# Attention by pairs of heads, with the pool and Fourier products between them and the local mask as a product with the identity

**Trace summary.** The page is one execution under the profiler, slowest core; times in us unless marked ns, Lnnn a source line. Parts: engine busy times, 40 slices in busy tenths (PEclk is TensorE's granted clock), DMA queues, the critical chain, the costliest instruction groups (busy, mean ns, idle before and its releaser), DMA issues. The chain is left out here.

```text
span 3128.8 us, 51619 instructions
## 1 busy us (share of the span) xinstructions
PE 3008.4 (96%) x17532; PEld 2645.9 (85%) x17532; DVE 2349.3 (75%) x4923; ACT 1418.6 (45%) x2797; POOL 628.4 (20%) x556
## 2 busy tenths in 40 slices
PE   7899999999999999899999999999999999999999
PEld 5758877888778999778987899999789987999998
DVE  5577787877665687656978888788666888887887
ACT  5354334333446565565366433333565276333332
POOL 0000000000000000255253222222356071222221
PEclk7999999999989999899999999999999999999999
DMA  6105553446223555434617999999334609998996
GB/s 218 55 20 191 188 181 129 148 135 195 78 71 123 160 175 185 150 113 136 212 57 263 327 360 355 328 358 351 131 108 151 225 8 344 347 358 329 353 360 251
DMA packets 176411, 643.46 MB, mean 206 GB/s; under 512 B 20352, under 2 KB 20736, under 8 KB 175360
## 3 DMA queue, kind: packets, MB, share of 16 engines
q1 hardware_dynamic: 138672, 504.62, 46.7%
q0 software_dynamic: 36864, 134.23, 11.7%
q10 hardware_dynamic: 720, 2.71, 0.2%
HBM read 640.44 MB, written 1.05 MB: 205 GB/s over the span
## 5 line engine op out<-in xcount | busy, mean ns | idle before, releaser
L374 ACT ACTIVATE split<-ring 128x512 fp32r<-128x512 f32 (+1 forms) x644 | 397.4, 624 | 620.7 <-PE ps L258 585.8
L258 PE MATMUL ps<-hT,split 128*128 128x512 f32 (+1 forms) x3504 | 631.1, 341 | 6.4 <-DVEq L358 3.4
L258 PEld LDWEIGHTS ps<-hT,split 128*128 128x128 f32 x3504 | 545.8, 191 | 91.5 <-DVE hT L649 11.8
L383 POOL TENSOR_TENSOR split<-ring,split 128x512 fp32r<-128x512 f32 x184 | 243.2, 1332 | 1449.5 <-ACT split L374 1444.8
L2862 PE MATMUL ps<-h2F,gates 128*128 128x192 f32 x3008 | 519.1, 326 | 0.0
L2862 PEld LDWEIGHTS ps<-h2F,gates 128*128 128x128 f32 x3008 | 498.2, 190 | 14.7
L383 DVE TENSOR_TENSOR split<-ring,split 128x512 fp32r<-128x512 f32 (+1 forms) x460 | 307.5, 679 | 233.8 <-ACT split L374 231.8
L2937 ACT ACTIVATE split<-ring 128x512 fp32r<-128x512 f32 x504 | 316.4, 629 | 290.7 <-PE ps L2879 256.2
L2852 POOL DMA_INDIRECT gates<-peer_rows,row_at x256 | 264.9, 1035 | 785.4 <-DVE row_act L3008 426.4
L3001 DVE TENSOR_TENSOR split<-ring,split 128x512 fp32r<-128x512 f32 x504 | 341.6, 689 | 102.6 <-ACT split L2937 99.3
L2875 PE MATMUL ps<-split,chunk 128*128 128x512 f32 x512 | 226.8, 443 | 4.2 <-DVE chunk L2970 4.0
(11 more groups left out here) (396 smaller groups left out, 4646.0 us busy)
## 6 DMA issues: line engine op xcount, KB each, us to landing
ring<-peer_v SPq DMA_DIRECT2D x256, 512.0 KB, 6.0
gates<-peer_u SPq DMA_DIRECT2D x200, 512.0 KB, 7.1
ring<-w_up SPq DMA_DIRECT2D x88, 512.0 KB, 3.7
ring<-w_choose SPq DMA_DIRECT2D x88, 512.0 KB, 4.1
ring<-w_mixing SPq DMA_DIRECT2D x68, 512.0 KB, 3.6
ring<-w_merge SPq DMA_DIRECT2D x64, 512.0 KB, 4.0
ring<-w_down SPq DMA_DIRECT2D x44, 512.0 KB, 3.6
mix_row_ring<-w_mod SPq DMA_DIRECT2D x40, 512.0 KB, 3.6
```

Of the source, the lines that this page charges most:

```text
L258: ins = nc.tensor.matmul(out, lhsT(a), rhs(b), start=first and n == 0, stop=last and n == len(PASSES) - 1)
L374: self.nc.scalar.activation(self.split[:, self.half_slot(s), 0, cols], self.ring[:, self.slot(s), cols], ACT.Copy).then_inc(self.high_read ...
L383: (ops or self.nc.vector).tensor_tensor(self.split[:, self.half_slot(s), 1, cols], self.ring[:, self.slot(s), cols], self.split[:, self.ha ...
```

**Timings so far.**

| what | value |
|---|---|
| median of three runs | 3136.24 us |
| the profiled execution's own time | 3130.6 us |
| its span | 3128.8 us |
| PE busy | 3008.4 us (96%) |
| DVE busy | 2349.3 us (75%) |
| ACT busy | 1418.6 us (45%) |
| mean granted clock of TensorE | 0.974 |

**Computes.**

```python
s = q[b, h] @ k[h // 4].T * 64 ** -0.5             # latent queries: 256 latent + 256 context keys
s = where(abs(latent_key - query) <= 128, s, -1e30)  # latent keys only
m = maximum(s.max(), sink[h])                      # context queries see the 256 context keys, no mask
p = exp(s - m) / (exp(s - m).sum() + exp(sink[h] - m))
o[b, h] = p @ v[h // 4]
pooled = (windowed_mean(u) - u) @ pool_w * pool_scale   # windows 2, 4, 8, 16, 64 channels each
four = real(fft over 256 tokens and over 64 channels of f)
```

**Change tried.** Two heads that share a query chunk (rows 0 to 63 and 64 to 127) are taken together. Their score products alternate between the two halves of the rows, their weighing products between the two halves of the columns. The mask is added in PSUM by f32 products of the identity with the 128 columns of the mask that hold masked entries. VectorE takes the maximum of both heads out of PSUM in one instruction, ScalarE scales and takes the exponentials out of PSUM. Instead of normalising and transposing, TensorE multiplies the exponentials with a diagonal matrix of the inverse sums, which VectorE makes from the identity. One product of the pool and Fourier branches is made between two pairs, and their stage is gone; the two weight tiles of the merge are split halfway through. The query blocks of layer 0 are taken in turn, one of 512 keys and one of 256.

```diff
+def attention_stage(k, q_tokens, ahead, reload=()):
+
+
+    nc, keys, groups = k.nc, SEQ + CTX, len(POOL_WINDOWS)
+    blocks = [b for first in range(TB) for b in range(first, q_tokens // P, TB)]
+    pairs = [(b, c) for first in range(0, len(blocks), q_tokens // SEQ) for c in range(QC)
+             for b in blocks[first:first + q_tokens // SEQ]]
+    n = len(pairs)
...
+    def key_cols(u):
+        return slice(first_key(pairs[u][0]), keys)
+
+    def scores_of(u):
+        return k.ps[:, 2 * (u % 2):2 * (u % 2) + 2, :]
+
+    def exps_of(u):
+        return k.exps[:, 2 * (u % 2):2 * (u % 2) + 2, :]
+
+    def turned_of(u):
+        return k.probsT[:, 2 * (u % 2):2 * (u % 2) + 2, :]
+
+    def inverse_of(u):
+        return k.qkT[:, 3 + u % 2, 0:SEQ].rearrange("p (g t) -> p g t", g=2)
...
+                b, c = pairs[u]
                 if u >= 2:
-                    pe.wait_ge(masked, u - 1)
-                product(nc, k.ps[:, u % 2, first_key(b):keys],
-                        lambda p: k.qk_split[base:base + HD, p, 1 + h % QC, b * P:(b + 1) * P],
-                        lambda p: k.qk_split[base:base + HD, p, 0, first_key(b):keys], True, True).then_inc(scored, 1)
+                    pe.wait_ge(exp_ready, 3 * (u - 2) + 2)
+                for i, (x, y) in enumerate(PASSES):
+                    for m in range(2):
+                        rows = slice(HD * m, HD * (m + 1))
+                        last = nc.tensor.matmul(scores_of(u)[:, m, key_cols(u)], k.qk_split[rows, x, 1 + c, b * P:(b + 1) * P],
+                                                k.qk_split[rows, y, 0, key_cols(u)], start=i == 0,
+                                                stop=b >= TB and i == len(PASSES) - 1, skip_group_check=True)
+                if b < TB:
+                    other = slice((TB - 1 - b) * P, (TB - b) * P)
+                    for m in range(2):
+                        last = nc.tensor.matmul(scores_of(u)[:, m, other], k.const("ident"),
+                                                k.const1("window")[:, b * 2 * SEQ:(b + 1) * 2 * SEQ][:, other],
+                                                start=False, stop=True, skip_group_check=True)
+                last.then_inc(scored, 1)
...
             def turn(u):
-                b, _ = units[u]
-                pe.wait_ge(probs_ready, u + 1)
-                if u >= 2:
-                    pe.wait_ge(probs_turned, u - 1)
-                for j in range(first_key(b) // P, keys // P):
-                    last = nc.tensor.transpose(k.ps[:, 2 + u % 2, j * P:(j + 1) * P],
-                                               k.probs[:, u % 2, j * P:(j + 1) * P], k.const("ident"))
-                last.then_inc(turned, 1)
+                pe.wait_ge(inverse_ready, u + 1)
+                for m, copied in enumerate((first_kept, second_kept)):
+                    if u >= 1:
+                        pe.wait_ge(copied, u)
+                    for j in range(first_key(pairs[u][0]) // P, keys // P):
+                        last = nc.tensor.matmul(k.ps[:, 4 + m, j * P:(j + 1) * P], exps_of(u)[:, m, j * P:(j + 1) * P],
+                                                inverse_of(u)[:, m, :], start=True, stop=True)
+                    last.then_inc(turned, 1)
 
             def weigh(u):
-                b, _ = units[u]
-                out, rows, _, _ = output(u)
-                pe.wait_ge(probs_turned, u + 1)
-                if u >= 4:
-                    pe.wait_ge(kept, u - 3)
-                first = first_key(b) // P
+                out, _, _ = output(u)
+                pe.wait_ge(first_kept, u + 1)
+                pe.wait_ge(second_kept, u + 1)
+                if u >= 1:
+                    pe.wait_ge(kept, u)
+                else:
+                    pe.wait_ge(step_kept, 2)
+                first = first_key(pairs[u][0]) // P
                 for j in range(first, keys // P):
-                    last = nc.tensor.matmul(out, k.natural[:, j, rows],
-                                            k.probsT[:, u % 2, j * P:(j + 1) * P], start=j == first, stop=j == keys // P - 1)
+                    for m in range(2):
+                        rows = slice(HD * m, HD * (m + 1))
+                        last = nc.tensor.matmul(out[rows, :], k.natural[:, j, rows], turned_of(u)[:, m, j * P:(j + 1) * P],
+                                                start=j == first, stop=j == keys // P - 1, skip_group_check=True)
                 last.then_inc(weighed, 1)
+
+            def make(t):
+                kind, s, a = steps[t]
+                out = step_bank(t)
+                if t >= 2:
+                    pe.wait_ge(step_kept, t if t > 2 else 1)
+                if kind == "timed":
+                    for b in range(TB):
+                        last = nc.tensor.matmul(out, k.natural[:, s * TB + b, KW + POOLW + a * P:KW + POOLW + (a + 1) * P],
+                                                dft[:, b, :], start=b == 0, stop=b == TB - 1)
+                elif kind == "pooled":
+                    if reload and t == 2:
+                        pe.wait_ge(reloaded, 16)
+                    for b in range(TB):
+                        for half in range(2):
+                            g = 2 * a + half
+                            last = nc.tensor.matmul(out[HD * half:HD * (half + 1), 0:SEQ],
+                                                    k.natural[:, s * TB + b, KW + g * HD:KW + (g + 1) * HD],
+                                                    pool[:, b, g, :], start=b == 0, stop=b == TB - 1, skip_group_check=True)
+                elif kind == "channeled":
+                    for part in range(2):
+                        last = nc.tensor.matmul(out[:, 0:SEQ], k.const1("dft_chan")[:, part * P:(part + 1) * P],
+                                                k.qkT[:, a, part * SEQ:(part + 1) * SEQ], start=part == 0, stop=part == 1)
+                else:
+                    for half in range(2):
+                        rows = slice(HD * half, HD * (half + 1))
+                        last = nc.tensor.matmul(out[rows, 0:SEQ], pool_w[rows, a, :], k.qkT[rows, 2, a * SEQ:(a + 1) * SEQ],
+                                                start=True, stop=True)
+                last.then_inc(step_made, 1)
 
             score(0)
             score(1)
-            for u in range(len(units)):
-                if u + 2 < len(units):
+            make(0)
+            make(1)
+            for u in range(n):
+                if u + 2 < len(steps):
+                    make(u + 2)
+                if u + 2 < n:
                     score(u + 2)
                 turn(u)
                 if u >= 1:
                     weigh(u - 1)
-            weigh(len(units) - 1)
+            weigh(n - 1)
 
+            def shift(u):
+                _, c = pairs[u]
                 dve.wait_ge(scored, u + 1)
+                nc.vector.reduce_max(stat(u, 0), scores_of(u)[:, :, key_cols(u)], AX_X).then_inc(max_ready, 1)
+                dve.wait_ge(max_ready, 3 * u + 1)
+                nc.vector.scalar_tensor_tensor(stat(u, 1), stat(u, 0), -scale, unsink[:, :, c], ALU.mult, ALU.min).then_inc(max_ready, 1)
+                dve.wait_ge(max_ready, 3 * u + 2)
+                nc.vector.tensor_tensor(stat(u, 2), stat(u, 1), unsink[:, :, c], ALU.subtract).then_inc(max_ready, 1)
+
+            def invert(u):
...
+                nc.vector.tensor_tensor(inverse_of(u), k.const("ident").unsqueeze(1).broadcast_to([P, 2, P]),
+                                        stat(u, 3).unsqueeze(2).broadcast_to([P, 2, P]), ALU.mult).then_inc(inverse_ready, 1)
...
+            def copy_second(u):
+                dve.wait_ge(turned, 2 * u + 2)
...
+                nc.vector.tensor_copy(turned_of(u)[:, 1, key_cols(u)], k.ps[:, 5, key_cols(u)]).then_inc(second_kept, 1)
...
-                keep(u)
+            shift(1)
+            invert(0)
+            for u in range(n):
+                if u + 2 < len(steps):
+                    keep_step(u + 2)
+                if u + 2 < n:
+                    shift(u + 2)
+                if u + 1 < n:
+                    invert(u + 1)
+                copy_second(u)
+                if u >= 1:
+                    keep_low(u - 1)
+                if u in (n // 2, n // 2 + 2):
+                    s = (u - n // 2) // 2
+                    ahead.low_ahead(dve, s, s)
+            keep_low(n - 1)
...
+                for m in range(2):
+                    nc.scalar.activation(exps_of(u)[:, m, key_cols(u)], scores_of(u)[:, m, key_cols(u)], ACT.Exp,
+                                         bias=stat(u, 1)[:, m:m + 1], scale=scale,
+                                         accum_out=stat(u, 3)[:, m:m + 1]).then_inc(exp_ready, 1)
...
             exponents(0)
-            for u in range(len(units)):
-                if u + 1 < len(units):
-                    exponents(u + 1)
-                copy_turned(u)
-                if u >= 2:
-                    keep_high(u - 2)
```

(166 more changed lines are left out.)

77 lines of the change are left out of this document (removed).

**Forecast.** TensorE was taken to bound the attention stages. Costs of 26.5 us less 20 us regained made 6 us slower without overlap, 9 faster with scores alone, 25 with both; a time between the last two gave 3136 - 16 = 3120 us, range 3100 to 3142.

**Effect.** New time over old: 0.9861, so faster.

| what | before | after |
|---|---|---|
| median of four runs | 3134.12 us | 3086.39 us |
| ratio, with its 95% interval | | 0.9861 (0.982 to 0.9902) |
| the profiled execution's own time | 3130.6 us | 3098.45 us |
| attention with pool and Fourier, layer 0 | 96.51 us | 74.30 us |
| the same, layer 1 | 63.20 us | 47.35 us |

The kernel became faster by 1.39%, 44 us of 3134 (31 to 56 by the interval); the two medians of the table lie 47.7 us apart. The two stretches, each from its first score product to the first product of the merge, account for 38.1 us; the rest of the span was 6 us longer in this pair of profiled executions and holds the same work, which is why the spans differ by 32.1 us only; 5.4 of these 6 us lie behind the second stretch.

A forecast was written before the change was run, and what follows sets the result against it.

The forecast's parts named there:

- TensorE bounds these stretches: Attention stages with pool and Fourier: TensorE busy 85.9 of 96.0 and 57.5 of 64.5 us; only 256-key heads wait for VectorE.
- VectorE stay below TensorE: Attention stages: without its masking and normalising passes, VectorE, busy 74.7 and 44.3 us before, should stay below TensorE.
- The overlap of halves: Products alternating between halves of TensorE's array may overlap: scores give back some 15 us, weighing some 16 more.
- scores alone: Only the score products of two heads overlap in TensorE's array, not the weighing: 9 us faster.
- both: Score products and weighing both overlap in the halves of TensorE's array: 25 us faster.
- What TensorE pays: Diagonal f32 products replacing transposes cost 14 + 3.5 us, mask records in 16 pairs 9 us: 26.5 us in all.
- Idle time that comes back: Of 28 us of waits, fills and stage boundaries in the attention stages, some 8 remain and 20 come back.
- The strongest way to the other side: Nothing overlaps in TensorE's array and the doubled records outweigh the idle time regained: 3143 us; slower was given 0.17.

**Why the prediction was right in its direction and wrong in its size.**

The forecast was 3120 us, 16 us faster than before, within 3100 to 3142. Measured were 3086 us, 44 us faster by the ratio: the direction was right and the range missed it. The "stretches" below are the parts of the execution from the first score product of an attention stage to the first product of the merge, one in each of the two layers; together they took 159.7 us before and 121.65 us after, 38.1 us less.

The main cause of the gain is that the products of two heads run at the same time in the two halves of TensorE's array. With the same products in an order that puts full-array work between the halves, the two stretches grew by 45.5 us and the kernel took 0.9992 of the time before (0.9976 to 1.0008), so nothing of the gain was left. The records give the overlap itself some 39.5 of these 45.5 us. With the overlap, six score products take 0.90 us where three took as much, and sixteen records of weighing 1.03 us where eight did.

Point by point:

- **TensorE bounds these stretches.** Right for the kernel before at 512 keys, once its first heads were through, and for the kernel after (busy 70.8 of 74.3 us). VectorE was nearer than it was said to be: with 28.9 of the 36 us of its work given back, the new kernel's stretches grew by 17.1 us, some 7 of them by a lower clock. The prediction asked of VectorE's relief only that VectorE stay below TensorE; it is a condition of some 45% of the gain.
- **The overlap of halves.** This is the step that failed. The prediction sized the scores at 15 us and the weighing at 16, 31 us together, and then took a time between "scores alone" (9 faster) and "both" (25 faster). Both overlap. By the records the scores save 0.45 us per head of 512 keys and 0.26 of 256 (six records of 256 columns take 0.55 us, three alone 0.54), the weighing 0.51 and 0.29, over 32 and 16 heads 39.5 us. So the two terms were sized too small, by some 4 and 5 us, and 8.5 us of the sum were then given up for doubt. The weighing's 16 us are 32 heads of 0.5 us, with nothing for the heads of 256 keys. The 45.5 us of the reordered kernel hold more than the overlap: its layer 1 ran at a granted clock of 0.95 over 66.9 us, some 3 us, and it cuts the mask and the diagonal products of a pair into two groups, some 0.4 us a pair of 512 keys. These parts come to somewhat more than 45.5 us, since some of them fill time in which TensorE waited before. The rows in hand bore on it: in the kernel before, eight records with weights 64 wide took 1.02 us and four of twice the columns with full weights 1.9 us, which asked for a gain in the weighing. The Trainium skill's page "TensorEngine Tiling (Array Packing)", section "Key Properties", says that different tiles can execute weight loads and products in parallel; the trace agrees for halves of rows (0.90 us for six) and for halves of columns (1.03 us for sixteen).
- **What TensorE pays.** 26.5 us were forecast: 17.5 for products with the diagonal matrix in place of transposes, 9 for the mask. The step was right in kind and somewhat too large. Eight records with the diagonal matrix took 0.94 us, and not 1.02, in place of a head's transposes in 0.58, and for 256 keys 0.54 in place of 0.37: over 32 and 16 heads 14.2 us. The mask takes 0.55 us in each of 16 pairs, 8.8 us as forecast. Together 23.0 us. With transposes put back in the new kernel and the normalising left out, one execution's stretches shrank by 10.9 us, since TensorE then waited for VectorE and lost some clock; the mask was not measured by taking it out.
- **Idle time that comes back.** 20 us were forecast, as waits, fills and stage boundaries. What is left over from the records is 38.1 - 39.5 + 14.2 + 8.8 = 21.6 us, so the size was about right, but it was not all waiting. TensorE's idle time in the stretches fell from 17.1 to 6.8 us, 10.3 us, and the clock accounts for some 8 more (next point); the other 3 us were not isolated. With pool and Fourier back in a stage of their own the stretches grew by 9.8 us, some 3.4 of them by a lower clock. The terms are not strictly additive.
- **The clock was left out of the prediction.** That the 20 us came out right is in part luck, since the clock's share was in them unnamed. The old kernel's granted clock of 0.86 in layer 1 stood in its rows. It was at 1.2 GHz for 16.5 us, after TensorE had waited 0.92 us at the stage's start and 2.17 us for the first normalised head; a head took 4.52 us there and 2.5 us at 2.4 GHz. From the first head's transposes to the fifth's the old kernel took 15.6 us in layer 1 and 11.7 in layer 0, and 9.7 us at 2.4 GHz, with the wait filled in layer 0: 6 and 2 us lost. In the new kernel 3.5 us of Fourier products stand where the wait was, and the granted clock is 1.00.

The sum for "both" was 24.5 us faster. The stretches gained 38.1 us, 13.6 more: 8.5 from the overlap, 3.5 from what TensorE pays and 1.6 from the idle time and the clock. The forecast of 16 us gave up 8.5 us besides.

The strongest way to the other side was that nothing overlaps and the time ends at 3143 us, 6.5 us slower. The reordered kernel is the nearest to that case. Its stretches were 7.4 us longer than the old kernel's, close to the estimate, but with some 3 us for the clock and the cut groups in them, which the estimate did not hold. Its whole time was the old kernel's, 3133 us against 3134; in the profiled executions this comes from a stretch long before the attention, from 30 to 60 us, where the reordered kernel had a granted clock of 0.77 and the old one 0.53, and so came to its attention 11 us sooner. Whether the others of its executions did the same is not on record.

**What to carry to other kernels.**

When two products each use half of TensorE's array (64 rows of contraction, or 64 output partitions), put them next to each other in the program; it halved their time here, some 39.5 us, and full-array products between them lost it (the stretches of 121.65 us grew by 45.5). Strict alternation matters less: three products of one half and then three of the other cost nothing, eight records and eight cost 0.5 us, 6.1 us over both stretches. Before counting such a gain, check that the vector engine has room in the shorter period, and look at the granted clock of the first microseconds of a stage, where a wait of 2 us was followed by 16.5 us at half the clock.

**What the runs showed of the hardware.**

- TensorE starts the products of one half of the array ahead of earlier ones of the other half. With three score products of head 0 and then three of head 1 in the program, two started within 0.13 us, where those of one head start 0.23 us apart or more, and the six took 0.90 us; with eight weighing records of each half in a row, the sixteen took 1.51 us against 1.03 alternating and about 2.04 one after the other. The first record of the second eight began 0.49 us behind the first of the first eight, so these were not side by side from the start. The records do not name the half; that it is the other half's follows from the starts. The Trainium skill's page "TensorE: Matmul & The Clock Gate", section "The mechanism", says that products start strictly in program order; this run's records don't agree, and the measurement decides here.
- A brief wait can cost more by the clock than by itself. The old kernel's 2.17 us wait was followed in layer 1 by 16.5 us at 1.2 GHz (a granted clock of 0.50), and in layer 0, after the same wait, by only some 6 us (0.50 from 138 to 144 us). With the wait filled the clock in layer 0 was 1.00 there and the first heads came 2.05 us sooner; in layer 1 the stretch became 5.2 us shorter.
- What is won there can be lost in the same stage. In layer 0 with the wait filled the granted clock was 0.66 from 203 to 213 us, around waits of 0.63, 0.90 and 1.02 us, where the kernel before had 1.00 around waits of 0.62, 0.90 and 1.02 us. The stretch ended 0.5 us longer. So like waits in another execution did not fix the clock that followed.
